# Two decoder blocks on one core: the order of the four versions in the loop over experts

## The chip, the cores and the metric

The kernel runs on one core of one Trainium2 chip. The metric is the device time of one execution in microseconds (us): the median of three timed runs. A profile of one more execution gives the trace that is quoted below. PE is TensorE (PEld its weight loads), DVE is VectorE, ACT is ScalarE, POOL is GpSimd, SP is SyncE, which issues the large DMAs. A "q" behind an engine's name stands for its sequencer, the part that reads instructions, takes branches and hands work to the engine.

## The reference

A sequence of 256 tokens of width 1024 in float32 goes through two blocks. The first block ends in a mixture of 32 experts, of which each token takes the four best:

```
logits = hf @ w_router + b_router
top_vals, top_idx = top_k(logits, 4);  gates = softmax(top_vals)
for each expert e, for the tokens that chose e:
    gu   = x @ w_gu[e] + b_gu[e]                       # 1024 x 2048
    gate = min(gu[:, :1024], 7);  up = clip(gu[:, 1024:], -7, 7)
    y    = ((up + 1) * gate * sigmoid(1.702 * gate)) @ w_down[e] + b_down[e]
    out[token] += gates[token, e] * y
```

The second block, two layers of attention, pooling, gating and a feed-forward part with a short convolution, follows and is not touched here.

## The kernel before

After the router, each engine holds the 32 counts of tokens in `counts_i`. An expert's tokens are worked on in rounds of 64 rows. PE, ACT and DVE each run a loop of 32 passes over the experts (lines 1291, 1798 and 2314), and in each pass `by_count` (line 604) reads the count into a register and chooses by branches (line 614) one of four versions of the pass, listed as most tokens and kind of work:

```
CLASSES = ((64, 1), (96, 2), (160, 3), (256, 4))
```

In PE's code, kind 1 is one wide round, kind 2 is one "double" (a wide round and a narrow one of 32 rows interleaved), kind 3 is a wide round and then a double, and kind 4 is four wide rounds. In the text these are the versions for up to 64, up to 96, up to 160 and over 160 tokens. A wide round on PE is: `biases` (line 1079), `gu_step` (1087, gate and up products against `w_gu`), `combine` (1055), turning the gates (1062), `gather` of the next tokens (1041), turning the hidden values (1068) and the gathered tokens (1048), `down_step` (1097, against `w_down`). Lines 1163 and 1173 are the narrow round's products and occur in a double alone. A pass ends with work for the next pass, so PE's first work of any version is line 1079.

All four versions stand one behind the other in the code of each engine; a pass branches into one, and at its end branches to the loop's end, where line 1291 (on PE) counts, compares and branches back to the loop's top. The sequencer reads its code from memory in pieces over DMA queues of their own, which the profile names q8 and q14, kind "instruction".

SP loads the weights of an expert in twelve pieces of 1 MB (eight of `w_gu`, four of `w_down`) into a ring that holds one expert; a piece of the next expert is issued when PE has done with the same piece of this one (`gu_used`, `dn_used`).

Of the kernel before, what the change touches and what calls it, by code (L numbers as in the profile page):

```python
# [56 lines left out]
CLASSES = ((64, 1), (96, 2), (160, 3), (256, 4))  # L57
# [187 lines left out]
def build(nc, dram, out, stop=None):  # L245
# [12 lines left out]
    with ctx:  # L258
# [345 lines left out]
        def by_count(eng, e, expert):  # L604


            n = eng.value_load(counts_i[0:1, bass.ds(e, 1)], min_val=0, max_val=T)

            def among(classes):
                (most, rounds), rest = classes[0], classes[1:]  # L610
                if not rest:
                    expert(e, rounds)
                    return
                with eng.If(n <= most):
                    expert(e, rounds)
                with eng.Else():
                    among(rest)

            among(CLASSES)

        block = ctx.enter_context(nc.Block())

# [187 lines left out]
        def _(pe):  # L810
# [480 lines left out]
            with pe.Fori(0, NE) as e:  # L1291
                by_count(pe, e, expert)
# [319 lines left out]
        def _(act):  # L1612
# [185 lines left out]
            with act.Fori(0, NE) as e:  # L1798
                by_count(act, e, expert)
# [194 lines left out]
        def _(dve):  # L1994
# [319 lines left out]
            with dve.Fori(0, NE) as e:  # L2314
                by_count(dve, e, expert)
# [448 lines left out]
```

## Time and profile before

| what | us |
|---|---|
| median of 3 timed runs (lowest to highest) | 2103.42 (2100.85 to 2105.77) |
| the profiled execution, time | 2105.42 |
| its span, first to last instruction | 2103.6 |
| PE busy in the span | 2004.7 (95%) |
| DVE, ACT busy | 905.7, 641.7 |
| mean granted TensorE clock, as a share of full speed | 0.985 |
| `w_gu` pieces of 1024 KB | 256 issues, 18.8 from issue to landing (median) |

The span is one execution on the chip; 1.8 us of its time lie around it. A busy share is an average over stages with different limits, so what a wait costs is read from the stage that it stands in. The expert loop lies between about 177 and 1187 us of the span. Branches are not counted as busy, but each has a duration on its sequencer.

### The profile page before, as it was taken

The numbers are of one execution on the slowest core, as the hardware profiler recorded it, in microseconds if no ns is written. First come the engines' busy times: TensorE is split into PE (matmuls) and PEld (weight loads), VectorE is DVE, ScalarE is ACT, GpSimd is POOL, SyncE is SP. The second block draws the span as 40 slices with busy tenths as digits, with TensorE's granted clock in tenths as the row PEclk, the third lists the DMA queues.
The fourth block names the chain that finished last, engine by engine and source line by source line (L and its number), as shares of the span: only waits on it lengthen the run. The fifth ranks groups of instructions, "written<-read, shape, count | busy, mean of one in ns | idle before, by whom it ended". The sixth has DMA issues, their size and how long they took to land.

```text
span 2103.6 us, 31681 instructions
## 1 busy us (share of the span) xinstructions
PE 2004.7 (95%) x12274; PEld 1293.0 (61%) x12275; DVE 905.7 (43%) x1591; ACT 641.7 (31%) x972; POOL 56.2 (3%) x65
## 2 busy tenths in 40 slices
PE   6998999989999999999999999999999999999999
PEld 4863333323332333233333598889999999799999
DVE  2523121212221222122122366876785449776874
ACT  1422111111110111011111335543564344634653
POOL 0000000000000000000000220000000020000000
PEclk8998999999999999999999999999999999999999
DMA  9786999579999999999999564324554644235553
GB/s 337 279 325 270 388 417 417 204 275 418 417 418 418 418 418 417 418 419 417 417 415 418 216 181 138 123 81 139 181 186 156 183 131 140 81 121 161 181 191 111
DMA packets 222050, 580.52 MB, mean 276 GB/s; under 512 B 23520, under 2 KB 142048, under 8 KB 185984
## 3 DMA queue, kind: packets, MB, share of 16 engines
q1 hardware_dynamic: 221952, 579.09, 72.4%
q8 instruction: 76, 1.25, 0.3%
q14 instruction: 22, 0.18, 0.0%
HBM read 577.74 MB, written 1.31 MB: 275 GB/s over the span
## 4 chain that ended last, share of the span: by engine, by line
PE 71%; DMA 12%; SPq 7%; DVE 4%; ACT 3%; issue 2%; ACTq 0%; DVEq 0%
PE bank L1087 13%; DMA ring<-in_w_gu 10%; PE bank L1097 8%; SPq L689 4%; PE bank L1355 3%; PE bank L816 3%; PE bank L1588 3%; PE bank L1356 3%; PE bank L1357 3%; PE bank L1590 3%; PE bank L1589 3%; SPq L691 3%; PE bank L1041 3%; PE bank L1055 3%; PE bank L886 2%
## 5 line engine op out<-in xcount | busy, mean ns | idle before, releaser
L1087 PE MATMUL bank<-ring,heap 128*64 128x512 f32 x2112 | 481.4, 603 | 27.2 <-DMA ring<-in_w_gu 27.2
L1087 PEld LDWEIGHTS bank<-ring,heap 128*64 128x64 f32 x2112 | 144.2, 138 | 343.0 <-issue 260.5
L2243 DVE TENSOR_SCALAR heap<-bank 128x256 f32<-128x256 f32 x66 | 24.9, 419 | 694.1 <-PE bank L1087 694.1
L1097 PE MATMUL bank<-ring,heap 128*64 128x512 f32 x1120 | 249.5, 596 | 0.4 <-DVE heap L2300 0.4
L1741 ACT ACT_TABLE_LOAD x32 | 41.1, 1283 | 510.2 <-DVE heap L2243 510.2
L1588 PE MATMUL bank<-h_hi,w_hi 128*128 128x256 f32 x640 | 183.1, 286 | 4.7 <-DVE w_lo L2570 4.7
L2570 DVE TENSOR_TENSOR w_lo<-ring,w_hi 128x2048 fp32r<-128x2048 f32 (+1 forms) x64 | 142.4, 2225 | 104.2 <-ACT w_hi L1947 104.2
L1355 PE MATMUL bank<-h_hi,w_hi 128*128 128x256 f32 x640 | 185.5, 290 | 1.2 <-DVE w_lo L2375 1.2
L1356 PE MATMUL bank<-h_lo,w_hi 128*128 128x256 f32 x640 | 182.7, 285 | 0.0
L1357 PE MATMUL bank<-h_hi,w_lo 128*128 128x256 f32 x640 | 182.6, 285 | 0.0
L1589 PE MATMUL bank<-h_lo,w_hi 128*128 128x256 f32 x640 | 182.5, 285 | 0.0
L1590 PE MATMUL bank<-h_hi,w_lo 128*128 128x256 f32 x640 | 182.5, 285 | 0.0
L1097 PEld LDWEIGHTS bank<-ring,heap 128*64 128x64 f32 x1120 | 75.5, 135 | 151.0 <-issue 145.0
L1947 ACT ACTIVATE w_hi<-ring 128x2048 fp32r<-128x2048 f32 (+1 forms) x64 | 119.1, 1861 | 151.6 <-PE bank L1590 88.7
L2375 DVE TENSOR_TENSOR w_lo<-ring,w_hi 128x2048 fp32r<-128x2048 f32 x52 | 119.3, 2294 | 28.4 <-ACT w_hi L1835 28.4
L1588 PEld LDWEIGHTS bank<-h_hi,w_hi 128*128 128x128 f32 x640 | 124.3, 194 | 5.1 <-DVE w_lo L2570 5.1
L1355 PEld LDWEIGHTS bank<-h_hi,w_hi 128*128 128x128 f32 x640 | 124.4, 194 | 4.3 <-DVE w_lo L2375 3.5
L1356 PEld LDWEIGHTS bank<-h_lo,w_hi 128*128 128x128 f32 x640 | 124.4, 194 | 0.2
L1357 PEld LDWEIGHTS bank<-h_hi,w_lo 128*128 128x128 f32 x640 | 124.4, 194 | 0.0
L1589 PEld LDWEIGHTS bank<-h_lo,w_hi 128*128 128x128 f32 x640 | 124.3, 194 | 0.1
L1590 PEld LDWEIGHTS bank<-h_hi,w_lo 128*128 128x128 f32 x640 | 124.3, 194 | 0.0
L1835 ACT ACTIVATE w_hi<-ring 128x2048 fp32r<-128x2048 f32 x52 | 99.2, 1907 | 79.6 <-PE bank L1357 55.8
(361 smaller groups left out, 2968.9 us busy)
## 6 DMA issues: line engine op xcount, KB each, us to landing
ring<-in_w_gu SPq DMA_DIRECT2D x256, 1024.0 KB, 18.8
ring<-in_w_down SPq DMA_DIRECT2D x128, 1024.0 KB, 20.3
ring<-in_ffn_w_up SPq DMA_DIRECT2D x44, 1024.0 KB, 7.7
ring<-in_w_in SPq DMA_DIRECT2D x32, 1024.0 KB, 8.0
ring<-in_w_ada SPq DMA_DIRECT2D x24, 1024.0 KB, 10.4
ring<-in_ffn_w_down SPq DMA_DIRECT2D x16, 1024.0 KB, 5.3
ring<-in_w_out SPq DMA_DIRECT2D x8, 1024.0 KB, 4.9
ring<-in_w_in SPq DMA_DIRECT2D x3, 2048.0 KB, 26.8
```

The lines of the kernel that those rows point to most:

```text
L1087: last = mm(psum[g][both[f], :], xgT[:, k % 4, k // 4, :], wt[:, g, :, :, f, :].rearrange("p i c n -> p (i c) n"), start=False, stop=k == ...
L1097: last = mm(psum[bank][FEW * f:FEW * f + n, :], x[:, o:o + n], wt[:, 512 * f:512 * (f + 1)], start=k == 0, stop=k == DT - 1)
L1355: mm(out, wh, x[0][:, k, :], start=k == 0, stop=False)
L1356: mm(out, wh, x[1][:, k, :], start=False, stop=False)
L1357: last = mm(out, wl, x[0][:, k, :], start=False, stop=k == nk - 1)
L1588: mm(b[:, g, :], wh, h_hi[:, k, :], start=k == 0, stop=False)
L1589: mm(b[:, g, :], wh, h_lo[:, k, :], start=False, stop=False)
L1590: last = mm(b[:, g, :], wl, h_hi[:, k, :], start=False, stop=k == DT - 1)
L1835: f(hi, src, ACT.Copy).then_inc(S["whi"].sem, 1)
L1947: f(hi, src, ACT.Copy).then_inc(S["whi"].sem, 1)
L2375: v.tensor_tensor(lo, src, hi.bitcast(F32), ALU.subtract).then_inc(S["wlo"].sem, 1)
L2570: v.tensor_tensor(lo, src, hi.bitcast(F32), ALU.subtract).then_inc(S["wlo"].sem, 1)
```

## The change

The chain of comparisons is written out by hand, in another order. The test for up to 64 tokens and its version stay first. Behind them now stand the version for over 160 tokens, then the one for up to 96, and last, next to the loop's end, the one for up to 160. No version's own instructions change, and the number of branches in the code stays the same.

```
-            def among(classes):
-                (most, rounds), rest = classes[0], classes[1:]
-                if not rest:
-                    expert(e, rounds)
-                    return
-                with eng.If(n <= most):
-                    expert(e, rounds)
+            (few, one), (more, two), (many, three), (_, four) = CLASSES
+            with eng.If(n <= few):
+                expert(e, one)
+            with eng.Else():
+                with eng.If(n > many):
+                    expert(e, four)
                 with eng.Else():
-                    among(rest)
-
-            among(CLASSES)
+                    with eng.If(n <= more):
+                        expert(e, two)
+                    with eng.Else():
+                        expert(e, three)
```

On PE, the code behind the version for up to 64 tokens was the test and the start of the version for up to 96 (lines 1186 and 1188 are its first):

```order
L1097 MATMUL bank<-ring,heap 64x512 x16
L614 UNCONDITIONAL_BRANCH
L614 COMPARE_AND_BRANCH
L1186 REGISTER_ALU
L1188 REGISTER_ALU
L1079 MATMUL bank<-bias_pair,bias_sel 128x512 x2
```

In the changed kernel, lines 1107 and 1109 there begin the four wide rounds of the version for over 160 tokens; behind these come the third test (line 616) and the version for up to 96:

```order
L1097 MATMUL bank<-ring,heap 64x512 x16
L610 UNCONDITIONAL_BRANCH
L613 COMPARE_AND_BRANCH
L1107 REGISTER_ALU
L1109 REGISTER_ALU
...
L1097 MATMUL bank<-ring,heap 64x512 x16
L613 UNCONDITIONAL_BRANCH
L616 COMPARE_AND_BRANCH
L1186 REGISTER_ALU
L1188 REGISTER_ALU
```

So the version for up to 96 tokens, and the test ahead of it, moved from right behind the first version to behind four wide rounds.

On PE, the code ahead of the loop's end (line 1291) was the last of the four wide rounds, which ends in line 1097:

```order
L1048 MATMUL bank<-consts_sb,heap 128x128 x4
L1097 MATMUL bank<-ring,heap 64x512 x16
L616 UNCONDITIONAL_BRANCH
L1291 REGISTER_ALU
L1291 COMPARE_AND_BRANCH
```

In the changed kernel it is the end of the double of the version for up to 160 tokens, which ends in line 1055:

```order
L1097 MATMUL bank<-ring,heap 64x512 x4
L1055 MATMUL bank<-heap 128x256 x8
L618 UNCONDITIONAL_BRANCH
L1291 REGISTER_ALU
L1291 COMPARE_AND_BRANCH
```

The version for up to 160 tokens moved from the third place to the last, against the loop's end, and the one for over 160 went from there to the second place. ACT and DVE have the same order of versions in their own loops.

## Rows read from the trace of the kernel before

**Rows 1.** The page's head, and PE's waits in the expert loop (us, times, longest).

```profile
span 2103.6 us, 31681 instructions
...
PE bank L1079 <- issue: 15.1, 3, 8.0
```

**Rows 2.** Windows: length, busy us (instructions) of PE, PEld, DVE, ACT, POOL; clock; DMA share; GB/s.

```profile
326.40:353.70 27.30, 27.04 (x134) 10.00 (x132) 5.55 (x16) 4.18 (x7) 0.00 (x0) 1.00 1.02 417
357.30:435.00 77.70, 77.15 (x472) 28.28 (x472) 12.60 (x35) 9.31 (x17) 0.00 (x0) 0.98 0.61 237
1027.70:1076.90 49.20, 48.68 (x342) 17.85 (x340) 8.64 (x25) 8.27 (x13) 0.00 (x0) 1.00 1.02 417
```

**Rows 3.** The chain that ended last: start us, us, what.

```profile
358.61 14.98 PE bank L1087 x64
...
444.28 14.81 PE bank L1087 x64
472.41 13.88 PE bank L1087 x64
...
596.50 25.05 DMA ring<-in_w_gu
...
986.85 26.29 DMA ring<-in_w_gu
```

**Rows 4.** Line 614's branches on PE's sequencer: 217:350, 350:352, 433:434, 1024:1026, 1075:1076 us.

```profile
L614 PEldq COMPARE_BRANCH  x9: 76/169/188, 240.5 to 349.3; - x9
...
L614 PEldq COMPARE_BRANCH  x2: 207/3138/6068, 350.7 to 350.9; - x2
...
L614 PEldq COMPARE_BRANCH  x1: 3702/3702/3702, 433.1 to 433.1; - x1
...
L614 PEldq COMPARE_BRANCH  x2: 69/138/208, 1024.8 to 1025.0; - x2
...
L614 PEldq COMPARE_BRANCH  x1: 172/172/172, 1075.1 to 1075.1; - x1
```

**Rows 5.** The loop's back branch, line 1291, at 436:438 us (ns min/median/max).

```profile
L1291 PEldq COMPARE_BRANCH  x1: 4893/4893/4893, 437.0 to 437.0; - x1
```

**Rows 6.** PE's first work of a pass, timelines at three places (idle before, releaser).

```profile
357.39 1.21 PE L1079 MATMUL bank<-bias_pair,bias_sel 128*128 128x512 f32 x2 [3.66 <-issue]
...
443.06 1.22 PE L1079 MATMUL bank<-bias_pair,bias_sel 128*128 128x512 f32 x2 [7.99 <-issue]
...
1076.99 0.73 PE L1079 MATMUL bank<-bias_pair,bias_sel 128*128 128x512 f32 x2
```

**Rows 7.** Code reads on q8: 350:357.3, 357.3:433, 433:443.1, 1024:1077, 1187:2103 (packets, MB, share).

```profile
q8 instruction: 1, 0.02, 0.9%
...
q8 instruction: 5, 0.08, 0.4%
...
q8 instruction: 4, 0.07, 3.4%
...
q8 instruction: 2, 0.03, 0.3%
...
q8 instruction: 53, 0.87, 0.4%
```

**Rows 8.** Windows, columns as in rows 2: DMA at the long branches, and the tail.

```profile
356.00:366.00 10.00, 8.61 (x32) 2.98 (x34) 0.00 (x0) 0.00 (x0) 0.00 (x0) 0.83 1.01 413
...
436.00:446.00 10.00, 2.94 (x8) 1.06 (x10) 0.00 (x0) 0.00 (x0) 0.00 (x0) 0.66 0.19 72
...
1066.00:1076.00 10.00, 10.00 (x48) 2.89 (x46) 0.00 (x0) 1.19 (x2) 0.00 (x0) 1.00 1.01 415
...
1187.00:2103.60 916.60, 896.70 (x6652) 839.49 (x6648) 632.81 (x831) 442.91 (x614) 55.90 (x60) 0.99 0.45 143
```

**Rows 9.** Line 614's branches on DVE's and ACT's sequencers, whole span (ns min/median/max).

```profile
L614 DVEq COMPARE_BRANCH  x67: 47/50/56, 174.2 to 1178.9; - x67
L614 ACTq COMPARE_BRANCH  x67: 37/40/45, 178.2 to 1186.0; - x67
```

## The prediction

> **What bounds the kernel now.** I read the waits first, then windows over single passes, then the chain, and last the branches on the sequencers. In the expert loop PE stops three times before line 1079, a pass's first work, with the releaser "issue": it waits for nothing that an engine or a data transfer owes it. That is 15.1 us together, the longest 8.0 [rows 1]. The windows show whose passes these are: an ordinary pass has 134 matmuls in 27.3 us, one wide round; the pass from 357 us has 472 and takes 77.7, the one from 1028 has 342 and takes 49.2 [rows 2]. These are the versions for up to 160 and for up to 96 tokens; I call their passes the long and the middle pass. Each occurs once, and the version for over 160 never: four wide rounds would show 4 x 134 = 536 matmuls.
>
> The long pass has a stop on either side, 3.66 us before and 7.99 behind it; the middle pass has none, the next pass's line 1079 follows at once [rows 6]. The branches give the reason. An ordinary branch of line 614 lasts 0.08 to 0.19 us; the one into the long pass lasts 6.07, the one out of it 3.70, and the branch back to the loop's top behind that 4.89 [rows 4, 5]. The queue of code reads moves at the same times: one read before 357.3 us, five within the pass, four at its end; two in the middle pass [rows 7]. In the tail 13,300 instructions of PE go with 53 reads of 0.87 MB in all, so a read brings about 251 instructions, 16 KB, a block [rows 7, 8]. The long version is 944 instructions (3.8 blocks), the middle one 682 (2.7), a wide round 266, so the version for over 160 about 1064 (4.2): estimates from the counts [rows 2].
>
> So PE's store of code keeps blocks over passes, a branch to a block that it doesn't hold waits for a read, and the long pass pushes out what the loop's end and top need. The middle pass reads two blocks and pushes out nothing that is used again: its first block was there, since its code begins right behind the version that every pass runs.
>
> What a stop costs depends on the stretch. From 472 us on PE runs an ordinary pass at full speed, from 596.50 the chain is DMA pieces up to 1013, and then PE again [rows 3]. The DMAs are nearly idle when the long pass ends (share 0.19 [rows 8]), because the ring is full; they start again when the next pass frees pieces. So later starts behind the long pass shift the DMA chain whole. From the middle pass on PE sets the end itself, in the tail 896.70 of 916.60 us busy [rows 8], and a stop there counts whole too.
>
> **The change part by part.** Ordinary passes run the same blocks at the same places: nothing. ACT and DVE move their versions too, but none of their branches ever lasted over 0.056 us [rows 9], so all of their loop is held; nothing.
>
> Into the long pass. Before, one long jump, over the middle version. Now two: from the first version over the four rounds to the third test, and from there over the middle version. Both targets are read for the first time, so both wait. The first costs what the one of before cost. The second begins when the first has ended, with PE idle, so it counts in full. At that time the DMAs are full (share 1.01 [rows 8]), as for the branch of 6.07. Lower bound 3.70, the branch with quiet DMAs; upper 7.3, if it suffers from the first block's follow-up read as the loop's back branch seems to (4.89 against 3.70, 1.2 more). I take **+6.1**, the nearest row.
>
> Out of the long pass. Its code now runs straight into the loop's end: the branch of 3.70 goes. The back branch stays. It would begin at about 433.2 instead of 437.0 and end at 438.1; in the row line 1079 starts 1.2 after its end (443.06 less 441.9), so at 439.3, 4.2 behind PE's stop at 435.07 instead of 7.99: **-3.8**. If the back branch lasts only 3.70 too, -5.0.
>
> Into the middle pass. Before, it cost nothing: two branches of 0.21 and 0.07 [rows 4]. Now the test and the version lie behind 4.2 blocks that no pass runs. The block was read once, in the long pass, but after it came at least the long version's four and those of the loop's top; six reads were enough to push out loop blocks [rows 7]. So I take a wait like the first one: 6.07, of which 3.66 stood as a stop, since the sequencer runs ahead of PE. The stop has a second price. The granted clock is 0.83 in the window behind it [rows 8], a mean of its two levels of 1.2 and 2.4 GHz, and the first work is slow: line 1079 takes 1.21 instead of 0.73, line 1087 14.98 instead of 13.88 [rows 3, 6], 1.6 together. **+5.2**; 0 if the block is still held, 6.4 with the dearer wait.
>
> Out of the middle pass. Before 0.17 [rows 4]. It read two blocks; now, apart from all that the loop uses, its 2.7 blocks lie over three, with one read ahead four, perhaps five. Two pushed out nothing, six pushed out the loop's end and top. Between these I take the side of six: the loop's own blocks and two more were all that was shown to fit. Then the branch to the loop's end and the one back both wait. DMA share there is 1.01 [rows 8], so 6.07 each: 1075.1 + 6.1 + 0.2 + 6.1 + 1.2 = 1088.7, against PE's stop at 1077.0: 11.7, and the clock's 1.4 (line 1079 0.49, line 1087 14.81 less 13.88): **+13.1**. With quiet DMAs 7.99 + 1.4 = 9.4; dearer 14.3; 0 if nothing used is pushed out.
>
> Sum: 6.1 - 3.8 + 5.2 + 13.1 = 20.6 on the profiled execution's 2105.4, which is 2.0 over the median of 2103.4. Against the median: **2124.0**. With the low ends (3.7 - 5.0 + 5.2 + 9.4 = 13.3) 2116.7, with the high ones (7.3 - 3.8 + 6.4 + 14.3 = 24.2) 2127.6.
>
> **The rivals.** First, the way out of the middle pass costs no more than before. The four or five blocks would push out only what no pass uses, the rest of the long version. For it: two did. Against it: six didn't. Time 2103.4 + 6.1 - 3.8 + 5.2 = 2110.9. The Trainium skill (Runtime: NRT & Kernel Launch, Instruction fetch mechanics) has a rule that ends near there: a taken branch to a block outside the current window of two forces a read before execution goes on. By that, leaving the middle pass would have waited before the change as it does after it. The trace disagrees: nine branches of up to 0.19 us between 217 and 350 us [rows 4], each pass's jump to the end among them, over more than two blocks.
>
> Second, the middle version's blocks outlast the passes between, and it waits nowhere: 2103.4 + 2.3 = 2105.7. For it: nothing was read in most of these passes. Against it: the loop's own blocks must come in after them. With this I count the case that nothing changes at all, 2103.4.
>
> Third, faster: the second jump into the long pass costs less than the 3.8 to 5.0 saved at its end, because the read ahead behind the first target is already bringing what it needs, and the middle pass waits nowhere. At no cost this gives 2098.4 to 2099.6; it is faster as long as the jump costs under 3.8. Against it: the target is 2.7 blocks further on, and the row shows reads one or two at a time.
>
> **How the numbers follow.** A difference within 0.2% (4.2 us) can't be told from none here. Likeliest case 0.60, its own range 2117 to 2128; middle pass's exit free 0.18; no wait in the middle pass, or no change, 0.13; the third 0.05; still slower, by waits in passes that follow, 0.04. The range 2108 to 2130 leaves out the second and third rivals and the last case, 0.2 or a little more. Faster 0.04, same 0.14 (2099.2 to 2107.6), slower 0.82.
>
> **What would show it.** In the changed profile: two branches of over 3 us into the long pass, and a stop of 9 to 11 us before its line 1079; behind it a stop of 3 to 5. In the middle pass a long branch at its start, two at its end, and stops of about 3.7 and 8 to 12; six or more code reads instead of two. The prediction is wrong if the middle pass ends without a long branch, or if the second jump into the long pass takes no longer than an ordinary one. It would also be wrong if the DMA chain from 596 us on starts no later although the long pass ends later.

## The result and the profile after

| | before | after |
|---|---|---|
| median, us (runs, lowest to highest) | 2102.14 (4, 2099.59 to 2105.77) | 2119.15 (4, 2116.88 to 2123.09) |
| profiled execution, time and span, us | 2105.42, 2103.6 | 2116.88, 2115.1 |
| PE busy, us; mean granted clock | 2004.7; 0.985 | 2005.1; 0.983 |

The ratio is 1.0083, with a 95% interval of 1.0070 to 1.0096: 17 us slower, on either bound of the interval more than the 0.2% that can be told from nothing. The forecast was 2124.0, its range 2108 to 2130.

First PE's waits in the loop: what it waited for, us in total, times, longest. [rows 1] had 15.1 us in three stops.

```profile
PE bank L1079 <- issue: 28.7, 5, 10.9
```

Then PE's timeline at the first work of a pass: start, us, what, and in brackets the idle time before it. The first four rows answer to [rows 6]: into the long pass, behind it, into the middle pass, behind it. The fifth is the pass that follows.

```profile
363.05 1.21 PE L1079 MATMUL bank<-bias_pair,bias_sel 128*128 128x512 f32 x2 [10.87 <-issue]
...
443.75 0.73 PE L1079 MATMUL bank<-bias_pair,bias_sel 128*128 128x512 f32 x2 [3.18 <-issue]
...
1032.56 1.22 PE L1079 MATMUL bank<-bias_pair,bias_sel 128*128 128x512 f32 x2 [3.62 <-issue]
...
1092.57 1.21 PE L1079 MATMUL bank<-bias_pair,bias_sel 128*128 128x512 f32 x2 [7.79 <-issue]
...
1121.66 0.73 PE L1079 MATMUL bank<-bias_pair,bias_sel 128*128 128x512 f32 x2
```

The stop into the long pass grew from 3.66 to 10.87, the one behind it shrank from 7.99 to 3.18, and the middle pass, which had none, has 3.62 ahead and 7.79 behind: 13.8 us more in all. Each stop has its branches on PE's sequencer (line, times, ns min/median/max, start in us), to be read against [rows 4, 5]:

```profile
L613 PEldq COMPARE_BRANCH  x1: 6092/6092/6092, 349.4 to 349.4; - x1
L616 PEldq COMPARE_BRANCH  x1: 7300/7300/7300, 355.5 to 355.5; - x1
...
L1291 PEldq COMPARE_BRANCH  x1: 3912/3912/3912, 438.7 to 438.7; - x1
...
L613 PEldq COMPARE_BRANCH  x1: 5994/5994/5994, 1026.2 to 1026.2; - x1
...
L616 PEldq COMPARE_BRANCH  x1: 3457/3457/3457, 1082.8 to 1082.8; - x1
L1291 PEldq COMPARE_BRANCH  x1: 5011/5011/5011, 1086.4 to 1086.4; - x1
```

Two long branches lead into the long pass and none but the jump back out of it. One leads into the middle pass, two out of it. The code reads around the middle pass, in the stretches 1025 to 1032.5, 1032.5 to 1084.8 and 1084.8 to 1093 us, are nine where [rows 7] had two:

```profile
q8 instruction: 1, 0.02, 0.9%
...
q8 instruction: 5, 0.08, 0.6%
...
q8 instruction: 3, 0.05, 3.6%
```

Windows of the long pass, the middle pass, a stretch just ahead of the middle pass's end, its two long branches, and the pass behind it (length, busy us of PE, PEld, DVE, ACT, POOL; granted clock; DMA share; GB/s), to be read against [rows 2, 8]:

```profile
363.06:440.60 77.54, 77.05 (x472) 28.21 (x472) 12.61 (x35) 9.32 (x17) 0.00 (x0) 0.98 0.53 202
...
1032.56:1084.80 52.24, 51.70 (x340) 18.58 (x340) 8.64 (x25) 7.68 (x12) 0.00 (x0) 0.94 0.97 386
...
1076.00:1080.00 4.00, 4.00 (x20) 0.90 (x18) 0.00 (x0) 0.00 (x0) 0.00 (x0) 1.00 0.73 289
1082.80:1086.30 3.50, 1.98 (x18) 1.44 (x16) 0.00 (x0) 0.60 (x1) 0.00 (x0) 1.00 0.87 282
1086.40:1091.40 5.00, 0.00 (x0) 0.00 (x0) 0.00 (x0) 0.00 (x0) 0.00 (x0) 0.83 0.22 79
...
1092.57:1121.00 28.43, 28.17 (x130) 10.51 (x132) 6.17 (x18) 3.58 (x6) 0.00 (x0) 0.93 0.78 314
```

The long pass's own work takes as long as before (77.05 against 77.15). The middle pass's took 48.68 at a clock of 1.00 and now takes 51.70 at 0.94: a price of the stop ahead of it, 3.0 us. The pass behind it lasts 1121.66 - 1092.57 = 29.1 us instead of 1104.20 - 1076.99 = 27.2 (the first row below, of the kernel before, and [rows 6]): 1.9 more. The other rows are the first work behind the loop, line 1379, before and after:

```profile
1104.20 0.73 PE L1079 MATMUL bank<-bias_pair,bias_sel 128*128 128x512 f32 x2
...
1190.47 1.75 PE L1379 MATMUL bank<-heap,ring 128*128 128x256 f32 x7 [1.83 <-DVE heap L2331]
```

```profile
1207.94 1.32 PE L1379 MATMUL bank<-heap,ring 128*128 128x256 f32 x5 [1.83 <-DVE heap L2331]
```

So the loop ends 17.5 us later. PE ran out of work ahead of the long pass 1.5 us earlier than before (363.05 - 10.87 = 352.18 against 357.39 - 3.66 = 353.73), so from there on the change cost 19.0. The two profiled executions differ by only 11.5 in all, since what follows line 1379 took 913.1 before and 907.2 after with the same instructions. That part varies from execution to execution (last section), and the medians even it out only in part.

### The profile page after: what moved, and what is told of

It reads as the page before. It is cut to its first block, busy times and chain, and to the rows that moved or that the text cites. A ratio compares the mean times of both kernels' runs of the same rounds, so it can differ in the third digit from the quotient of the medians.

```text
span 2115.1 us, 31681 instructions
## 1 busy us (share of the span) xinstructions
PE 2005.1 (95%) x12274; PEld 1289.5 (61%) x12275; DVE 906.0 (43%) x1591; ACT 641.9 (30%) x972; POOL 56.3 (3%) x65
## 4 chain that ended last, share of the span: by engine, by line
PE 70%; DMA 12%; SPq 7%; DVE 4%; ACT 3%; issue 3%; ACTq 0%; DVEq 0%
PE bank L1087 13%; DMA ring<-in_w_gu 9%; PE bank L1097 8%; SPq L689 4%; PE bank L1355 3%; PE bank L816 3%; PE bank L1357 3%; PE bank L1356 3%; PE bank L1588 3%; PE bank L1590 3%; PE bank L1589 3%; SPq L691 3%; PE bank L1041 3%; PE bank L1055 3%; PE bank L886 2%
```

## The experiments

Ratios are to the kernel before, timed beside it on the same chip; its medians there were 2100.7 to 2102.7 us. In every diff the changed kernel is the base unless another is named.

**1. The changed order on PE alone.** ACT and DVE take the chain of before.

```
+            if eng is nc.tensor:
+                (few, one), (more, two), (many, three), (_, four) = CLASSES
...
+            else:
+                def among(classes):
...
+                among(CLASSES)
```

> The changed order on PE alone; ACT and DVE keep the order of before. Theory (all of the loss is PE waiting for blocks of its own code): as the changed kernel, about +17 us on the median of before (2119), with the same stops before the first line of a pass: about 10.9 into the long pass, 3.2 behind it, 3.6 into the middle pass and 7.8 behind it. Rival (the order of ACT's or DVE's versions takes part, by a later start of their first work in a pass): clearly less, under +12.

Measured: 2121.63, ratio 1.0090 (1.0065 to 1.0115). PE's waits at a pass's first work, line 1092 here:

```profile
PE bank L1092 <- issue: 28.5, 5, 10.9
```

The changed kernel has 28.7. The loss is there with PE's order alone; experiment 2 looks at the rest.

**2. The changed order on ACT and DVE alone**, with the two branches the other way round.

> The changed order on ACT and DVE alone; PE keeps the order of before. Theory: no difference, within 4 us of before (2102), PE's stops as before (3.7 into the long pass, 8.0 behind it, none at the middle pass). Rival (ACT's or DVE's order takes part): +5 us or more.

Measured: 2101.77, ratio 0.9999 (0.9984 to 1.0013), and PE's stops are those of before:

```profile
PE bank L1092 <- issue: 14.7, 3, 7.8
```

So all of the loss is PE's.

**3. The long version last, the middle one in its old place.**

```
-                with eng.If(n > many):
-                    expert(e, four)
+                with eng.If(n <= more):
+                    expert(e, two)
                 with eng.Else():
-                    with eng.If(n <= more):
-                        expert(e, two)
+                    with eng.If(n > many):
+                        expert(e, four)
                     with eng.Else():
                         expert(e, three)
```

> Versions in the order up to 64, up to 96, over 160, up to 160, on every engine: the long version again last, next to the loop's end, reached by two jumps, but the middle version where it stood before, right behind the first. Theory (each stop belongs to a jump to code that PE doesn't hold): the long pass as in the changed kernel, 10 to 11 us of stop into it and about 3.2 behind it, and the middle pass with no stop on either side as before: +2.4 us in the loop, 2103 to 2107. Rival (the shift of the code as such, or the long version's new place, also makes the middle pass wait): about +17, 2117 to 2121.

Measured: 2101.24, ratio 1.0004 (0.9991 to 1.0017), that is -1.9 to +3.6 us. The timeline's first work of four passes, the long one, the one behind it, the middle one and the one behind that:

```profile
364.85 1.22 PE L1079 MATMUL bank<-bias_pair,bias_sel 128*128 128x512 f32 x2 [11.01 <-issue]
...
446.58 1.22 PE L1079 MATMUL bank<-bias_pair,bias_sel 128*128 128x512 f32 x2 [2.66 <-issue]
...
1033.74 0.73 PE L1079 MATMUL bank<-bias_pair,bias_sel 128*128 128x512 f32 x2
...
1083.02 0.73 PE L1079 MATMUL bank<-bias_pair,bias_sel 128*128 128x512 f32 x2
```

The long pass alone has the stops of the changed kernel, the middle pass none, and the 17 us are gone. What the long pass's move costs is too small for the timing; the rival's 17 is excluded. The median lies 2 us below the range that was expected, though in this profile line 1379 starts at 1196.5 us, 6.0 later than before.

**4. Less code ahead of the middle version.**

```
                 with eng.If(n > many):
-                    expert(e, four)
+                    expert(e, one)
```

> The changed order, but where the version for over 160 tokens stood, the one-round version stands a second time: 266 instead of some 1064 instructions of PE between the first version and the middle one. No expert of this input has over 160 tokens, so nothing that runs is changed; for such an expert the work of three rounds is left out. Theory (a jump waits because of how much code lies around it, not because of the order of the tests): the middle version's first block is still held, so its pass begins without a stop; one jump into the long pass waits, about 3.5 us of stop, the other doesn't; behind the long pass about 3.2; behind the middle pass one wait at most instead of two, a stop of 0 to 4. Sum against before -4.8 plus 0 to 5.4: 2097 to 2103. Rival (the order of the tests, with its one more test ahead of the middle version, costs the time): +12 to +17, 2114 to 2119.

Measured: 2101.57, ratio 1.0004 (0.9991 to 1.0017). The two branches of the long pass, then that of the middle one:

```profile
L613 PEldq COMPARE_BRANCH  x1: 330/330/330, 347.3 to 347.3; - x1
L616 PEldq COMPARE_BRANCH  x1: 7481/7481/7481, 347.7 to 347.7; - x1
...
L613 PEldq COMPARE_BRANCH  x1: 327/327/327, 1020.0 to 1020.0; - x1
```

The order of tests is that of the changed kernel, and the waits at the middle pass are gone on both sides. So it is the length of the code in between that costs (four wide rounds, about 4.2 blocks, against one), not the tests. The one wait into the long pass was 7.48 with 5.3 us of stop, where 3.5 had been expected, which takes back part of the gain.

**5. The long version second, the middle one last.**

```
                 with eng.If(n > more):
                     with eng.If(n <= many):
                         expert(e, three)
                     with eng.Else():
                         expert(e, four)
                 with eng.Else():
                     expert(e, two)
```

> Another order: up to 64; then, behind a test for over 96, up to 160 and over 160; up to 96 last, next to the loop's end. Theory (a jump waits when its block isn't held; PE holds about eight blocks and drops the one used longest ago): the long version now begins right behind the first, its pass begins without a stop (3.7 and about 1.2 of slow clock saved); its end jumps to a block that is still held, only the jump back waits, a stop of about 3 instead of 8.0; the middle pass begins with a stop of 3.6 and 1.5 to 3 of slow clock, and ends without one. Sum against before: -4.9 -5.0 +5.1 to 6.6, so -3 to -5 us. Rival (the version that lies between is what costs, wherever it lies, since two versions are again jumped over for the middle pass): +5 or more.

Measured: 2098.53, ratio 0.9975 (0.9959 to 0.9991): about 5 us under before by the ratio (0.25%, between 0.09 and 0.41%), 3.2 by the medians. It is clearly faster than the changed kernel. Against the kernel before the gain is small: its lower bound lies under the 0.2% that can be told from nothing. Its three long branches in the loop are the first pass's, the long version's jump to the loop's end, and the one into the middle pass; the two last:

```profile
L614 PEldq COMPARE_BRANCH  x1: 3745/3745/3745, 428.1 to 428.1; - x1
...
L613 PEldq COMPARE_BRANCH  x1: 5984/5984/5984, 1016.3 to 1016.3; - x1
```

One wait stands behind the long pass, as expected, but it is the jump out that waits (3.75) and not the jump back (0.24).

**6. A prefetch hint for the jump back**, on PE, in the changed kernel.

```
-            with pe.Fori(0, NE) as e:
+            with nc.Fori(0, NE, engines=[mybir.EngineType.PE], hint_back_edge=True) as e:
```

> The changed order, with a prefetch hint for the loop's jump back on PE, armed at the top of every pass. Theory (the jump back waits for a read of the loop's top): if the hint's read is made late in the pass, or keeps the block held, the long branches at the jump back, 3.9 and 5.0 us, go, and with them about 3 us of stop behind the long pass and about 4 behind the middle one: 2110 to 2113. If the hint is carried out at once at the top, where the block is held, nothing is gained: 2119, within 4. Rival (the jump back waits for something else than its code): its long branches stay in both cases, and a late read would be seen in the code reads without a gain; time 2119 to 2122.

Measured: 2105.43 (2102.37 to 2111.19), ratio 1.0024 (1.0011 to 1.0036): 12 to 14 of the 17 us are back. The hint itself and the jumps back from 444 us on:

```profile
L1291 PEldq BRANCH_PREFETCH_HINT  x32: 31/40/52, 178.5 to 1163.3; - x32
...
L1291 PEldq COMPARE_BRANCH  x26: 80/227/253, 444.5 to 1190.3; - x26
```

The stops behind the long and the middle pass are both gone, 19.2 us of stops are left of 28.7. More went than expected: the middle pass's jump to the loop's end, which the hint doesn't name, doesn't wait either.

**7. Falling order: the version that nearly every pass runs stands last.**

```
            with eng.If(n > many):      expert(e, four)
            with eng.Else():
                with eng.If(n > more):      expert(e, three)
                with eng.Else():
                    with eng.If(n > few):       expert(e, two)
                    with eng.Else():            expert(e, one)
```

> The tests and versions in falling order: over 160, up to 160, up to 96, up to 64 last. An ordinary pass now uses the loop's top, three tests far apart and the last version, which with one block read ahead of each makes nine blocks of 256 instructions. Theory (about eight blocks are held, the one used longest ago goes): each of 30 ordinary passes waits at the jump back and at three jumps into its version, four branches of 3.5 to 7.3 us, less the 2.4 by which they run ahead of PE: a stop of 14 to 25 us and 1.5 to 3 of slow clock a pass, 2550 to 2900 us in all. Rival (more than nine blocks are held, and the waits of the changed kernel come from first use of its code): stops only at first use, 2100 to 2125.

Measured: 2701.32, ratio 1.2854 (1.2826 to 1.2883). PE's waits, then its branches on the three tests and back (ns min/median/max), then the code reads between 181 and 1780 us:

```profile
PE bank L1079 <- issue: 592.5, 32, 20.6
```

```profile
L610 PEldq COMPARE_BRANCH  x31: 3925/6672/7441, 219.8 to 1738.5; - x31
L613 PEldq COMPARE_BRANCH  x32: 78/4780/7475, 226.3 to 1745.3; - x32
L616 PEldq COMPARE_BRANCH  x31: 82/4860/7097, 233.9 to 1750.1; - x31
L1291 PEldq COMPARE_BRANCH  x31: 79/6072/7512, 263.6 to 1779.5; - x31
```

```profile
q8 instruction: 283, 4.64, 1.6%
```

Four waits in an ordinary pass, 18.5 us of stop in the mean (592.5 / 32), so here nearly every pass pays what in the changed kernel two passes pay. The waits are no matter of first use: 283 reads over 31 passes are nine in each, as many as the loop has blocks by the count on which the expectation rests. The nine don't fit, while the loop of before, which by the same count uses about six, reads no code between 470 and 1024 us. The Trainium skill (Advanced Engine Details and Errata, ISA Cache) gives TensorE 128 KB in lines of 16 KB, 256 instructions, which would be eight. The runs agree: by that count nine blocks are read anew in every pass, and a read is 16 KB. The next line of that page of the Trainium skill, that there are only two lines, doesn't hold for TensorE here: ordinary passes of before jumped over more than two blocks, to the loop's end and back, in 0.08 to 0.23 us ([rows 4], and line 1291).

**8. One jump to the long version, which stands last.**

```
            band = (n + 31) // 64
            with eng.If(band != 2):
                with eng.If(n <= few):      expert(e, one)
                with eng.Else():
                    with eng.If(n <= more):     expert(e, two)
                    with eng.Else():            expert(e, four)
            with eng.Else():            expert(e, three)
```

> Versions up to 64, up to 96, over 160, and last up to 160, next to the loop's end; a first test on (count + 31) // 64 sends the experts with 97 to 160 tokens straight to the last version, so that one jump leads there instead of two. Theory: one wait into the long pass, a stop of 3.7 as before; behind it the code runs on into the loop's end, and the top is still held since only four or five blocks were read, so the 8.0 behind it goes and about 1.4 of slow clock with it; the middle pass as before. -8 to -10 us against before: 2091 to 2093. Rival (what saved or cost time is the place of the code alone, and two register operations a pass cost as much as a stop): 2100 or more.

Measured: 2102.05, ratio 1.0000 (0.9989 to 1.0011), a miss. The jump back behind the long pass doesn't wait (0.34 instead of 4.89), as the theory has it, but the middle pass's jump out, which is free in the kernel before, now waits, with a stop of 5.8:

```profile
L615 PEldq COMPARE_BRANCH  x2: 76/3014/5951, 1015.4 to 1065.1; - x2
```

**9 to 12. The hint in other orders.** The hint of experiment 6 in the kernels of 5 and 8 and in the kernel before, and then the second of these again.

> The order up to 64, up to 160, over 160, up to 96, with the prefetch hint for PE's jump back. Theory (the hint keeps the loop's top and end from being pushed out, as the run of the changed order with it showed no long branch at a pass's end): the stop of 3.4 behind the long pass goes and its clock price with it, the stop of 3.5 into the middle pass stays: about 4 us less than that order without the hint (2098.5), 2093 to 2096, 0.3 to 0.4% under before. Rival (the hint helped the changed order only because its loop was over the edge; it costs a read of its own here): 2098 or more.

> The order with one direct jump to the long version at the loop's end (up to 64, up to 96, over 160, up to 160; first test on (count + 31) // 64), with the prefetch hint for PE's jump back. Theory (the middle pass's jump to the loop's end waited for a block that newer reads had pushed out, and the hint keeps it): the stop of 5.8 behind the middle pass goes with its 2.1 of slow clock; left are the stop of 3.3 into the long pass and that of the first pass: 8 to 10 us under before, 2092 to 2094. Rival (the jump to the loop's end isn't covered by a hint for the jump back): the stop of 5.8 stays, 2100 to 2103.

> The kernel before, with the prefetch hint for PE's jump back, its order untouched. Theory: behind the long pass the jump back no longer waits (4.9), nor the jump to the loop's end (3.7) if the hint keeps both; the stop of 8.0 shrinks to 0 to 4 and some of the slow clock goes: 2092 to 2098, 4 to 10 us less than before. Rival (the jump back waits for something else, or the hint only takes effect with the versions as the changed kernel has them): 2100 to 2103.

> The order with one direct jump and the hint once more, unchanged. Its profiled execution ended the expert loop 9.1 us earlier than before and yet the median of its runs was that of before. First explanation (the loop gains the same in every execution, and the rest of the program, which took 907 to 916 us in the profiled executions so far, hides it): the profile again shows no stop at the end of the middle pass and a loop that ends 7 to 10 us earlier than before's, and the median lies at 2092 to 2099. Second (the jump out of the middle pass waits in some executions and not in others): the profile may show a stop of about 6 us there; median again 2098 to 2102.

Measured: with the order of 5, 2097.90, ratio 0.9987 (0.9976 to 0.9999), and a wait of 3.70 at the long version's jump out, as without the hint: no gain from the hint is seen there, where the jump back had not waited without it either. In the kernel before, 2102.29, ratio 1.0004 (0.9995 to 1.0012): the jump back waits 3.16 instead of 4.89, and no time is gained. With the order of 8, 2100.71, ratio 0.9997 (0.9982 to 1.0011), though its profile has no wait at the middle pass's end; when it was run again, 2101.01, ratio 0.9990 (0.9977 to 1.0003), its profile has one. So the gains that were expected of 9, 10 and 11 did not come. First the profile of experiment 10, then of 12:

```profile
L615 PEldq COMPARE_BRANCH  x2: 79/136/194, 1016.2 to 1065.8; - x2
```

```profile
L615 PEldq COMPARE_BRANCH  x2: 79/3008/5937, 1018.3 to 1067.8; - x2
```

The same program waits there in one execution and not in another; the two ran on different chips. So the explanation of experiment 12 that the loop gains the same each time falls; how often the wait comes isn't known from two profiles.

## Why the prediction came out as it did

**Into the long pass:** forecast +6.1, measured 10.87 - 3.66 = +7.2. Two waits, as said. The second branch took 7.30 and not 6.07: the upper bound, which counted the first block's follow-up read. It was nearly the same in experiments 1, 3 and 4 (7.27, 7.52, 7.48), so the bound was the right value.

**Out of the long pass:** forecast -3.8, measured 3.18 - 7.99 = -4.8. The jump out went. The jump back took 3.91 instead of 4.89, which is the case that had been priced at -5.0. The slow clock behind the stop, which the forecast took as unchanged, cost 0.3 more: the pass behind it lasts 472.64 - 443.75 = 28.9 us instead of 471.67 - 443.06 = 28.6. With it the term is -4.5.

**Into the middle pass:** forecast +5.2, of which 3.66 stop and 1.6 clock. The stop is 3.62; the slow clock behind it cost 3.0 (51.70 against 48.68 of PE's work). The price of a clock was carried over from behind another stop, and it isn't the same behind each.

**Out of the middle pass: the step that missed most.** Forecast +13.1, measured 7.79 + 1.9 = 9.7. Both branches wait, as said; the stop lies just under the 8 to 12 that had been named. But they were priced at 6.07 each, as with full DMAs, from the DMA share of 1.01 ahead of the pass's end in the kernel before. In the changed kernel the share was 0.73 at 1076 to 1080 us, 0.87 (282 GB/s) during the first branch and 0.22 during the second, and they took 3.46 and 5.01: nearly the pair behind the long pass of before (3.70 and 4.89), which had been given as the lower bound, 7.99 + 1.4. In experiment 8, whose middle pass has no stop ahead of it, the DMAs were still full at that exit, and the jump out took 5.95:

```profile
1065.10:1071.00 5.90, 1.99 (x18) 1.46 (x16) 0.00 (x0) 0.60 (x1) 0.00 (x0) 0.96 1.03 407
```

The changed kernel's middle pass lasts longer, by the stop and the slow clock at its start, and SP issued nothing between 1083.4 us and the first work of the next pass; before, that gap was 1075.7 to 1079.8. That the ring was full by then is the reading that fits; no run varies it alone. It had been read of the long pass and not applied here.

**The sum** of these is 7.2 - 4.5 + 6.6 + 9.7 = 19.0, against 20.6 forecast and 19.0 read in the loop; the medians give 17.0. The forecast's misses, two terms too low and two too high, partly cancelled, so its sum came nearer than its largest miss of 3.4: that much was luck. The DMA chain starts later, as forecast, and runs on later to its end (start, us, what; against [rows 3]):

```profile
597.64 25.09 DMA ring<-in_w_gu
...
987.98 26.31 DMA ring<-in_w_gu
```

1.1 us later, or 2.7 counted from where PE ran out of work ahead of the long pass, against 2.3 forecast. So the first half's small sum passed through the DMA-bound stretch whole.

**The rivals.** That the middle pass's exit would be free: it waited, in the changed kernel and in experiment 1. That its blocks would still be held: they weren't; they are if the version between is short (experiment 4). That the second jump would be cheaper than what is saved: it was the dearest of all. By the rule of a window of two blocks (the Trainium skill, Runtime: NRT & Kernel Launch, Instruction fetch mechanics) the middle pass's exit of before would have waited, and it did not [rows 4].

**What stays open:** which block is dropped. Experiments 1 to 4 were expected from the plainer statement that a jump to code that PE doesn't hold waits, and their waits came at the jumps named. "About eight, the one used longest ago goes" was put forward behind them. It foretold the waits of 7; in 5 it named the wrong one of two jumps, in 8 it missed one, and experiments 10 and 12 show that one of them depends on more than the program. Where the borders of the blocks fall in each order isn't known either; it shifts with every order, and no run varies it alone. What the hint reads, and why it removes both waits in 6 and at most one elsewhere, isn't shown.

Small gains read from one profile stay open too. Line 1379, the first work behind the loop, starts 6.0 us later than before in the profile of experiment 3, 5.1 earlier in that of 4, and 9.0 earlier in that of 10 (line 1380 there). The medians show none of these, and their intervals reach no further than 3.8 us to either side.

## What to carry to other kernels

Count the code of a loop in blocks of some 250 instructions, for each engine by itself: what every pass uses should fit with room to spare, so the version that nearly every pass runs belongs first and the rare long ones where few jumps cross them. A version that never runs costs nothing by itself, but it moves the others apart, and a rare pass then pays on its way in and again for what it has pushed out. A wait on a sequencer is found in the durations of its branches and in the code reads; and before a price is carried from one stop to another, ask what the DMAs and the granted clock will be doing in that window once the change has moved it, and not only what they do there now.

## What the runs showed of the hardware

Outside experiment 7, how long a branch of PE waited for its code goes with what the DMAs did during it. With the DMAs full (share 0.98 to 1.03, 364 to 419 GB/s) it took 5.9 to 6.3 us, but for two first passes with 5.2 and 7.1. With a share of 0.78 to 0.90, some 280 GB/s, it took 3.4 to 3.9. Right behind another jump it took 7.3 to 7.5 with full DMAs, and as the jump back behind a long jump out, at a share of 0.16 to 0.26, 3.2 to 5.0. In these runs the slow clock behind a stop did not follow the stop's length: the pass behind a stop of 2.6 us lasted its ordinary 27.2 in experiment 1, the one behind 2.7 lasted 30.3 in experiment 3, and the one behind 7.8 lasted 29.1 in the changed kernel.

The part behind the loop took between 907 and 916 us in different executions. First the window from the loop's end to the span's end in the kernel of experiment 9, then in that of 8, columns as above:

```profile
1183.00:2090.40 907.40, 888.99 (x6636) 832.28 (x6636) 632.99 (x831) 443.00 (x614) 55.98 (x60) 1.00 0.46 144
```

```profile
1186.64:2102.90 916.26, 896.58 (x6637) 839.89 (x6636) 632.89 (x831) 442.83 (x614) 55.89 (x60) 0.99 0.45 143
```

The difference is PE's busy time, and it arises at four places, by 1 to 4 us each. One of them, in the kernel before, and the same work in experiment 9:

```profile
1718.00:1726.00 8.00, 8.00 (x43) 5.21 (x42) 0.00 (x0) 7.95 (x14) 0.00 (x0) 1.00 0.11 15
1726.00:1734.00 8.00, 8.00 (x43) 8.00 (x43) 2.57 (x3) 2.37 (x2) 0.00 (x0) 0.57 0.75 247
```

```profile
1717.40:1725.40 8.00, 8.00 (x65) 7.79 (x65) 2.57 (x3) 3.11 (x4) 0.00 (x0) 1.00 0.75 248
```

The granted clock was 0.57 in the one, for the most part the lower of its two levels, and 1.00 in the other, with 43 and 65 matmuls in the same 8 us; ahead of the drop PE had been busy at 1.00, from 1723.8 us on with matmuls of a single column, which ran ahead of this work in experiment 9 as well. So two profiles of one kernel can differ by more than most of the terms above. Stage by stage they can be compared; their spans can't.
